# Layer 1's prompt attention with keys on partitions, four heads to a matmul and split products

## The chip, the cores and the metric

The program runs on one core of one Trainium2 chip, in one launch. The metric is the device time of that core in microseconds; the kernel before takes 1725.12 us (median of three runs, 1725.08 to 1725.94). The engines are TensorE (PE in the profile, its weight loads PEld), VectorE (DVE), ScalarE (ACT), GpSimd (POOL) and SyncE (SP). Each follows its own instruction stream, and semaphores order them.

## The reference

A prompt of 512 tokens and eight samples of one token pass two layers. Layer 0 has an attention with an indexer, layer 1 the "forgetting" attention that this change is about; a gated MLP with a short convolution follows each. The model width is 1024, with 16 query heads and 4 key heads of 64, so one key head serves a group of four query heads.

```python
def fox_attend(q, cq, qpos, k, v, ck, kpos):
    qg = q.reshape(B, Tq, N_KV_HEADS, GROUP, HEAD_DIM).astype(f32)
    logits = jnp.einsum('bqkgd,bskd->bkgqs', qg, k.astype(f32)) * (HEAD_DIM ** -0.5)
    ...
    logits = logits + (cq_ - ck_)
    causal = kpos[None, :] <= qpos[:, None]
    p = jax.nn.softmax(jnp.where(causal, logits, -jnp.inf), axis=-1)
    o = jnp.einsum('bkgqs,bskd->bqkgd', p.astype(v.dtype), v)
```

Here `c` is the running sum over tokens of the log-forget value of each head; `cq` is that of the query, `ck` that of the key. Everything is float32.

## The kernel before, in words

Activations lie with features on partitions and the 520 tokens (512 of the prompt, 8 samples) on the free axis. Large products are split: each operand is a high part in the rounded format fp32r and a low part, the remainder, and three matmuls (high by high, low by high, high by low) replace one in float32. Weights come in panels of 1 MB through four ring slots; for each half panel ScalarE writes the high part (`split_high`) and VectorE or GpSimd the low part (`split_low`).

The order on every engine is the order in which its function is written; nothing reorders it. Phases end in `phase_end`, where the four compute engines wait for each other. Layer 1's mixer has these phases:

- **The head** (`pe_head`, `act_head`, `dve_head`, `pool_head`). After the modulation GpSimd clears two tiles, loads the 0/1 selector `hsel` (`pool_fixed`), issues eight gathers of the samples' past log-forget values (`gather_logf`), waits for them and then copies the keys into `kaug`, which has 64 key features and 16 rows of summed log-forgets on its partitions. TensorE computes keys, values and the gate; VectorE (`dve_gate`) orders the past values and adds the gate's bias, ScalarE (`act_gate`) takes absolute value, exp and ln. On ScalarE the evacuation of the value tiles stands behind `act_gate`.
- **The attention** (`pe_attn`, `act_attn`, `dve_attn`, `pool_attn`, with `l` = 1). It goes over four head groups, and in each over 16 units of one query tile of 128 and one head. A unit: TensorE makes logits with queries on partitions, `w` keys wide (128 to 512), in plain float32 with 80 contraction rows, so that the selector adds the key's forget term. VectorE scales them, adds the causal mask, writes them to `Sm` and takes the maximum in one operation (L1473), then two operations on one column (L1481, L1483). ScalarE takes exp with the row sum (L1395). TensorE transposes the probabilities (L1319), ScalarE copies them (L1403), TensorE multiplies them by the values (L1328). After four heads VectorE takes the reciprocals of the four row sums (L1446), scales the outputs (L1448), and TensorE turns them (L1337). Between the units TensorE computes the next group's queries (`pe_qpart`, L1257), or in the last group turns the samples' cached keys (`pe_keys`). GpSimd makes the samples' query copies and the next weights' low half.
- **The samples' attention** (`pe_samp` and its fellows), then the output projection.

## Time and profile before

| | us |
|---|---|
| median of the runs | 1725.12 |
| span of the profiled execution, first to last instruction | 1727.8 |
| TensorE busy in it | 1564.5 |
| VectorE busy | 791.7 |
| ScalarE busy | 666.3 |
| GpSimd busy | 206.8 |

The durations shown below come from the one profiled execution, whose span is 2.7 us above the median of the runs. Its busy times are unions of what an engine did, and say nothing on whether someone waited for it; for this the timelines give in square brackets how long an engine had been idle before an instruction, and what released it. A matmul in float32 appears as two instructions, one in fp32r as one. Layer 1's attention lies at about 1010 to 1203 us of the span.

### The profile page before, as it was taken

The numbers are of one execution on the slowest core, as the hardware profiler recorded it, in microseconds if no ns is written. First come the engines' busy times: TensorE is split into PE (matmuls) and PEld (weight loads), VectorE is DVE, ScalarE is ACT, GpSimd is POOL, SyncE is SP. The second block draws the span as 40 slices with busy tenths as digits, with TensorE's granted clock in tenths as the row PEclk, the third lists the DMA queues.
The fourth block names the chain that finished last, engine by engine and source line by source line (L and its number), as shares of the span: only waits on it lengthen the run. The fifth ranks groups of instructions, "written<-read, shape, count | busy, mean of one in ns | idle before, by whom it ended". The sixth has DMA issues, their size and how long they took to land.

```text
span 1727.8 us, 30862 instructions
## 1 busy us (share of the span) xinstructions
PE 1564.5 (91%) x12129; PEld 1403.1 (81%) x12129; DVE 791.7 (46%) x1723; ACT 666.3 (39%) x1191; POOL 206.8 (12%) x313
## 2 busy tenths in 40 slices
PE   6888888989798999999999778899697999998998
PEld 4874566776497999998899767787497999997998
DVE  1437877774345333334344534443335433344344
ACT  4524334443235333334333444445225333334224
POOL 0222311111111000000000421110212000000012
PEclk9899778898898999999999988899898999999999
DMA  9337620022523455454141130003721322222121
GB/s 292 110 126 244 195 98 25 0 110 101 206 97 100 146 170 170 142 174 158 54 132 55 39 125 25 24 29 122 264 91 57 98 84 86 97 85 78 39 97 50
DMA packets 154553, 189.79 MB, mean 110 GB/s; under 512 B 6806, under 2 KB 148414, under 8 KB 150167
## 3 DMA queue, kind: packets, MB, share of 16 engines
q1 hardware_dynamic: 144930, 147.90, 26.9%
q0 software_dynamic: 5600, 36.44, 5.7%
q10 hardware_dynamic: 3936, 4.24, 0.8%
q8 instruction: 61, 1.00, 0.2%
q14 instruction: 26, 0.21, 0.0%
HBM read 183.92 MB, written 4.83 MB: 109 GB/s over the span
## 4 chain that ended last, share of the span: by engine, by line
PE 72%; issue 9%; DVE 8%; ACT 4%; DMA 3%; POOL 2%; POOLq 0%; DVEq 0%; ACTq 0%; SPq 0%; PEldq 0%
PE ps L548 54%; PE ps L1328 2%; PE ps L574 2%; PE ps L1257 2%; PE ps L1310 2%; DMA ring<-in_w_ada 2%; PE ps L1278 1%; DVE arena L1491 1%; PE ps L1546 1%; PE ps L1319 1%; PE ps L585 1%; DVE arena L1483 1%; DVE arena L1473 1%; PE ps L647 1%; ACT arena L1395 1%
## 5 line engine op out<-in xcount | busy, mean ns | idle before, releaser
L548 PE MATMUL ps<-hH,wH 128*128 128x260 f32 x2608 | 537.3, 288 | 53.2 <-DVE hL L732 26.1
L548 PE MATMUL ps<-hH,wL 128*128 128x260 f32 x2608 | 532.3, 286 | 0.0
L548 PE MATMUL ps<-hL,wH 128*128 128x260 f32 x2608 | 531.7, 286 | 0.0
L548 PEld LDWEIGHTS ps<-hH,wH 128*128 128x128 f32 x2608 | 409.7, 192 | 61.6 <-issue 59.4
L532 DVE TENSOR_TENSOR wL<-ring,wH 128x1024 fp32r<-128x1024 f32 (+1 forms) x164 | 196.2, 1198 | 532.0 <-ACT wH L526 531.8
L526 ACT ACTIVATE wH<-ring 128x1024 fp32r<-128x1024 f32 (+1 forms) x182 | 188.5, 1037 | 572.2 <-PE ps L548 552.4
L548 PEld LDWEIGHTS ps<-hH,wL 128*128 128x128 f32 x2608 | 409.1, 192 | 0.0
L548 PEld LDWEIGHTS ps<-hL,wH 128*128 128x128 f32 x2608 | 408.7, 192 | 0.0
L1395 ACT ACTIVATE arena<-arena 128x128 f32<-128x128 f32 (+3 forms) x128 | 72.2, 564 | 186.3 <-DVE arena L1477 101.7
L1310 PE MATMUL ps<-arena 80*128 (+4 forms) x256 | 101.8, 489 | 7.7 <-DVE arena L1376 2.6
L1328 PE MATMUL ps<-arena 128*128 (+1 forms) x640 | 92.0, 278 | 13.8 <-ACT arena L1403 13.2
L1328 PEld LDWEIGHTS ps<-arena 128*128 128x128 f32 x640 | 85.3, 199 | 22.0 <-issue 11.3
L1319 PEld LDWEIGHTS ps<-const,arena 128*128 128x128 f32 x320 | 43.7, 148 | 36.9 <-issue 23.3
L1875 POOL COPY arena<-arena 128x10 f32 (+1 forms) x44 | 10.0, 227 | 504.8 <-ACT arena L1789 504.8
L1257 PE MATMUL ps<-hH,wH 128*128 128x260 f32 x224 | 56.9, 340 | 11.5 <-DVE sq L1432 7.9
L1319 PE MATMUL ps<-const,arena 128*128 128x128 f32 x320 | 60.7, 288 | 2.2 <-ACT arena L1395 2.2
L1473 DVE CUSTOM_DVE_ANT_0 arena<-ps,const 128x128 f32<-128x128 f32 (+3 forms) x64 | 31.2, 488 | 65.7 <-ACT arena L1395 37.3
L1914 DVE TENSOR_TENSOR hL<-arena,hH 128x2080 fp32r<-128x2080 f32 (+1 forms) x24 | 51.4, 2142 | 19.4 <-ACT hH L1909 19.4
L574 PE MATMUL ps<-ring,cT 128*32 128x256 f32 x768 | 55.5, 422 | 5.2 <-DMA ring<-in_w_ada 4.8
L708 POOL TENSOR_TENSOR rt<-rt,sq 128x520 f32<-128x520 f32 x20 | 26.1, 1307 | 275.9 <-ACT sq L662 274.6
L1403 ACT ACTIVATE arena<-ps 128x128 f32<-128x128 f32 (+3 forms) x128 | 53.9, 421 | 8.4 <-PE ps L1319 7.8
L1310 PEld LDWEIGHTS ps<-arena 80*128 80x128 f32 x256 | 45.0, 220 | 12.3 <-issue 7.7
(297 smaller groups left out, 1827.0 us busy)
## 6 DMA issues: line engine op xcount, KB each, us to landing
ring<-in_w_ada SPq DMA_DIRECT2D x48, 1024.0 KB, 8.1
ring<-in_w_up SPq DMA_DIRECT2D x44, 1024.0 KB, 5.1
ring<-in_w_down SPq DMA_DIRECT2D x16, 1024.0 KB, 5.4
ring<-in_w_in_a SPq DMA_DIRECT2D x8, 1024.0 KB, 7.0
ring<-in_w_down SPq DMA_DIRECT2D x8, 768.0 KB, 4.6
ring<-in_w_in_b SPq DMA_DIRECT2D x6, 1024.0 KB, 5.3
ring<-in_w_o_a SPq DMA_DIRECT2D x4, 1024.0 KB, 10.1
ring<-in_w_o_b SPq DMA_DIRECT2D x4, 1024.0 KB, 10.0
```

The lines of the kernel that those rows point to most:

```text
L526: act.activation(wH[:, h, 0:nk, 0:cols], panel_view(s)[:, HK * h:HK * h + nk, 0:cols], ACT.Copy).then_inc(S("w_hi"), 1)
L532: eng.tensor_tensor(wL[:, h, 0:nk, 0:cols], panel_view(s)[:, HK * h:HK * h + nk, 0:cols], wH[:, h, 0:nk, 0:cols].bitcast(F32), ALU.subtrac ...
L548: ins = pe.matmul(ps[:, 2 * p + half, 0:HT], w[:, h, kc, t * P:t * P + P], mov[:, k0 + kc, half * HT:half * HT + HT], start=(first and kc ...
L574: ins = pe.matmul(ps[q:q + 32, bank, 0:PC], cT[:, kc, :], panel_view(s)[:, kc, :], start=(kc < 4), stop=(kc >= 4))
L1257: ins = pe.matmul(ps[:, 2 * QPAIR + half, 0:HT], w[:, h, kc, t * P:t * P + P], mov[:, HK * h + kc, half * HT:half * HT + HT], start=(h + k ...
L1310: pe.matmul(ps[:, u % 2, 0:w], qst[0:K, hh, qt * P:qt * P + P], kaug[0:K, ds(g, 1), 0:w].rearrange("p o t -> p (o t)"), start=True, stop=T ...
L1319: ins = pe.transpose(ps[:, 2 + v % 2, kb * P:kb * P + P], Pr[:, v % 2, kb * P:kb * P + P], ident)
L1328: ins = pe.matmul(ps[:, 4, hh * HD:hh * HD + HD], PT[:, v % 2, kb * P:kb * P + P], Vt[:, kb, ds(g * HD, HD)], start=(kb == 0), stop=(kb == ...
L1395: act.activation(Pr[:, u % 2, 0:w], Sm[:, u % 2, 0:w], ACT.Exp, bias=nm[:, u:u + 1], accum_out=lsum[:, u:u + 1]).then_inc(S("at_p"), 1)
L1403: act.activation(PT[:, v % 2, 0:w], ps[:, 2 + v % 2, 0:w], ACT.Copy).then_inc(S("at_pt"), 1)
L1473: dve.tensor_tensor_reduce(Sm[:, u % 2, 0:w], ps[:, u % 2, 0:w], mask, SCALE, -3e38, ALU.add, ALU.max, mx[:, u:u + 1])\
L1914: dve.tensor_tensor(hL[:, HK * h:HK * h + nk, :], gT[:, g0:g0 + nk, :], hH[:, HK * h:HK * h + nk, :].bitcast(F32), ALU.subtract)\
```

## The change

Layer 1's attention gets functions of its own; layer 0's is untouched. The logits are computed twice.

- **Logits for the maxima** (`pe_maxes`, `dve_maxes`): as before one head and one query tile at a time with queries on partitions, by two fp32r matmuls of `w` columns. VectorE takes the maximum and writes the logits into a tile that no one reads. The four maxima of a tile, with the queries' forget term, are written as a high and a low part into `topr`, TensorE turns them (`pe_top`), and VectorE multiplies them by the head selector into eight rows of `qb` (`dve_rows`).
- **Logits for the probabilities** (`pe_scores`): keys on partitions, the four heads of a query tile side by side as 512 columns. `ka` holds a key's high part twice, `kb_` its low part, 32 rows with the forget sums and 8 rows of ones; `qa` holds the query's high and low part, `qb` its high part, the selectors and the rows with the negated maximum. A third matmul adds the causal mask on the diagonal. ScalarE takes exp over 128x512 and copies the high part; the low part is made by VectorE in even steps and by GpSimd in odd ones (`low_half`).
- **Values** (`pe_values`): three fp32r matmuls of 512 columns a step, with values as the stationary operand. Beside them 64 columns of ones give the row sums in 64 partitions. `dve_norm` takes the reciprocal of these 64x512 sums and multiplies.

A group has ten steps, one for each pair of query tile and key block at or below the diagonal. `MAXES` and `TURNS` set in which steps maxima and turns are made: the last query tile's in steps 2 and 3, those of the next group's first three tiles in steps 7 to 9, those of the very first group ahead of the loop. `NEXT_Q` spreads the next queries' projection over steps 0 to 5. The arena is laid out anew for these tiles. Names in the diff as `S1("a1_mx")` are semaphores used again from layer 0, with their count so far added by `since`.

In the head, GpSimd's `pool_rows` fills the fixed parts, `pool_head` writes the keys' high parts, `dve_head` their low parts, and the forget sums are made in 32 rows.

```diff
+                if l == 1 and t < 2:
+                    dve.wait_ge(*since("k1_hi", t + 1))
+                    for half in range(2):
+                        lo, g = HD * half, 2 * t + half
+                        ins = dve.tensor_tensor(kb_[0:HD, g, :], raws[1][lo:lo + HD, t, 0:SEQ], ka[lo:lo + HD, g, :].bitcast(F32), ALU.subtract)
+                    ins.then_inc(S1("k1_lo"), 1)
...
-            pool.dma_start(qst[HD:HD + NH, :, 0:SEQ], I["hsel"]).then_inc(S("in_hsel"), 16)
-            pool.wait_ge(S("in_hsel"), 16 * (l + 1))
+                pool.dma_start(qst[HD:HD + NH, :, 0:SEQ], I["hsel"]).then_inc(S("in_hsel"), 16)
+                pool.wait_ge(S("in_hsel"), 16)
+
+        def pool_rows(pool):
+
+            in_turn(pool, pool.tensor_copy(qb[HD:96, :, :], const[HD:96, K_HS:K_HS + GR].unsqueeze(2).to_broadcast([32, GR, SEQ])))
+            in_turn(pool, pool.memset(kb_[96:P, :, :].bitcast(F32), 0.0))
+            in_turn(pool, pool.memset(kb_[96:104, :, :].bitcast(F32), 1.0))
+            pool.memset(vsplit[:, 0, :, :, 1, :].bitcast(F32), 1.0)
+            pool.memset(vsplit[:, 1, :, :, 1, :].bitcast(F32), 0.0)
+            pool.memset(top[:, :, :], 0.0)
+            pool.tensor_copy(identR[:, :], ident)
+            pool.tensor_scalar(causR[:, :], const[:, K_TRI + 384:K_TRI + 384 + P], -1.0, -NEG, ALU.add, ALU.mult).then_inc(S1("a1_fixed"), 1)
+            pool.wait_ge(*since("a1_fixed", 1))
...
-                if kind == "k":
+                if kind == "k" and l == 1:
+                    pool.wait_ge(S("gate_pe"), 1)
+                    for half in range(2):
+                        lo = HD * half
+                        ins = pool.tensor_copy(ka[lo:lo + HD, 2 * t + half, :], src[lo:lo + HD, 0:SEQ])
+                        if half == 0:
+                            in_turn(pool, ins)
+                    ins.then_inc(S1("k1_hi"), 1)
+                    pool.wait_ge(*since("k1_hi", t + 1))
+                    for half in range(2):
+                        lo = HD * half
+                        in_turn(pool, pool.tensor_copy(ka[HD - lo:P - lo, 2 * t + half, :], ka[lo:lo + HD, 2 * t + half, :].bitcast(F32)))
...
+        PAIRS = [(qt, kb) for qt in range(QT) for kb in range(qt + 1)]
+        NP = len(PAIRS)
+        FIRST = (0, 1, 3, 6)
+        MAXES = {2: ((0, 3, (0, 1)),), 3: ((0, 3, (2, 3)),), 7: ((1, 0, (0, 1, 2, 3)),), 8: ((1, 1, (0, 1, 2, 3)),), 9: ((1, 2, (0, 1, 2, 3)),)}
+        TURNS = {0: ((0, 2),), 4: ((0, 3),), 8: ((1, 0),), 9: ((1, 1),)}
+        NEXT_Q = {0: (0, 1, 2), 1: (3, 4, 5), 2: (6, 7), 3: (8, 9, 10), 4: (11, 12, 13), 5: (14, 15)}
+        PART = (slice(0, 3 * P), slice(3 * P, SEQ))
...
+        def pe_maxes(pe, g, qt, heads):
+            w, s = (qt + 1) * P, step_no(g, qt)
+            for h in heads:
+                n = GR * s + h
+                if h == 0:
+                    for name in ("a1_hi", "a1_lo", "a1_b"):
+                        pe.wait_ge(*since(name, 4 * g + (2 if qt < 3 else 4)))
+                if h == 0 and s:
+                    pe.wait_ge(*since("a1_rows", s))
+                if n >= 2:
+                    pe.wait_ge(*since("a1_md", n - 1))
+                q = slice(qt * P, qt * P + P)
+                pe.matmul(ps[:, h % 2, 0:w], qa[:, h, q], ka[:, g, 0:w], start=True, stop=False)
+                pe.matmul(ps[:, h % 2, 0:w], qb[0:96, h, q], kb_[0:96, g, 0:w], start=False, stop=True).then_inc(S1("a1_mx"), 1)
...
+        def pe_scores(pe, i):
+            g, (qt, kb) = i // NP, PAIRS[i % NP]
+            if kb == 0:
+                pe.wait_ge(*since("a1_rows", step_no(g, qt) + 1))
+            if i >= 2:
+                pe.wait_ge(*since("a1_p", i - 1))
+            out, q, k = ps[:, 2 + i % 2, :], slice(qt * P, qt * P + P), slice(kb * P, kb * P + P)
+            pe.matmul(out, ka[:, g, k], qa[:, :, q], start=True, stop=False)
+            ins = pe.matmul(out, kb_[:, g, k], qb[:, :, q], start=False, stop=(kb < qt))
+            if kb == qt:
+                ins = pe.matmul(out, identR[:, :], causR[:, :].unsqueeze(1).to_broadcast([P, GR, P]), start=False, stop=True)
+            ins.then_inc(S1("a1_s"), 1)
...
+        def pe_values(pe, i):
+            g, (qt, kb) = i // NP, PAIRS[i % NP]
+            s = step_no(g, qt)
+            if kb == 0 and s >= 2:
+                pe.wait_ge(*since("a1_n", s - 1))
+            pe.wait_ge(*since(low_sem(i), i // 2 + 1))
+            if i == 0:
+                pe.wait_ge(*since("v1_lo", 1))
+            out = ps[:, 4 + s % 2, :]
+            pe.matmul(out, values(0, kb, g), ph[:, i % 2, :], start=(kb == 0), stop=False)
+            pe.matmul(out, values(1, kb, g), ph[:, i % 2, :], start=False, stop=False)
+            pe.matmul(out, values(0, kb, g), pl[:, i % 2, :], start=False, stop=(kb == qt)).then_inc(S1("a1_o"), 1)
+        def pe_attn1(pe):
+            for n in range(16):
+                pe_qpanel(pe, 0, n)
+            pe.wait_ge(*since("a1_fixed", 1))
+            pe.wait_ge(*since("a1_ck", NKV))
+            for qt in range(3):
+                pe_maxes(pe, 0, qt, range(GR))
+                if qt < 2:
+                    pe_top(pe, 0, qt)
+            for i in range(NKV * NP + 2):
+                g, j = i // NP, i % NP
+                if i >= 2:
+                    pe_values(pe, i - 2)
+                if g == NKV:
+                    continue
+                pe_scores(pe, i)
+                for up, qt in TURNS.get(j, ()):
+                    if g + up < NKV:
+                        pe_top(pe, g + up, qt)
+                for up, qt, heads in MAXES.get(j, ()):
+                    if g + up < NKV:
+                        pe_maxes(pe, g + up, qt, heads)
+                if g + 1 < NKV:
+                    for n in NEXT_Q.get(j, ()):
+                        pe_qpanel(pe, g + 1, n)
+                elif j < 8:
+                    if j == 0:
+                        pe.wait_ge(*since("a1_raw", 2 * NKV))
+                    for m in (2 * j, 2 * j + 1):
+                        pe_keys(pe, 1, m)
...
+        def act_attn1(act):
...
+            for i in range(NKV * NP):
+                g, j = i // NP, i % NP
+                act.wait_ge(*since("a1_s", i + 1))
+                if i >= 2:
+                    act.wait_ge(*since("a1_o", i - 1))
+                act.activation(prob[:, i % 2, :], ps[:, 2 + i % 2, :], ACT.Exp, scale=SCALE).then_inc(S1("a1_p"), 1)
+                act.wait_ge(*since("a1_p", i + 1))
+                act.activation(ph[:, i % 2, :], prob[:, i % 2, :], ACT.Copy).then_inc(S1("a1_ph"), 1)
...
+        def dve_maxes(dve, g, qt, heads):
+            w, s = (qt + 1) * P, step_no(g, qt)
+            for h in heads:
+                n = GR * s + h
+                dve.wait_ge(*since("a1_mx", n + 1))
+                settle(dve)
+                dve.tensor_tensor_reduce(junk[:, 0:w], ps[:, h % 2, 0:w], const[:, K_CAU + SEQ - w:K_CAU + SEQ], SCALE, -3e38,
+                                         ALU.add, ALU.max, mxr[:, s % 2, h:h + 1]).then_inc(S1("a1_md"), 1)
+                dve.wait_ge(*since("a1_md", n + 1))
+            if h == GR - 1:
+                c = cq[:, qt, g * GR:g * GR + GR]
+                if s >= 2:
+                    dve.wait_ge(*since("a1_t", s - 1))
+                dve.tensor_tensor(mxc, mxr[:, s % 2, :], c, ALU.add).then_inc(S1("a1_c"), 1)
+                dve.wait_ge(*since("a1_c", 3 * s + 1))
+                dve.tensor_tensor(nmx, c, mxc, ALU.subtract).then_inc(S1("a1_c"), 1)
+                dve.wait_ge(*since("a1_c", 3 * s + 2))
+                dve.tensor_scalar(topr[:, s % 2, 96:100], nmx, 1.0 / SCALE, None, ALU.mult).then_inc(S1("a1_c"), 1)
+                dve.wait_ge(*since("a1_c", 3 * s + 3))
+                dve.scalar_tensor_tensor(out=top[:, s % 2, 100:104], in0=nmx, scalar=1.0 / SCALE, in1=top[:, s % 2, 96:100],
+                                         op0=ALU.mult, op1=ALU.subtract).then_inc(S1("a1_top"), 1)
+        def dve_rows(dve, g, qt):
+            s = step_no(g, qt)
+            dve.wait_ge(*since("a1_t", s + 1))
+            dve.tensor_tensor(qb[96:P, :, qt * P:qt * P + P], ps[96:P, 0, 0:P].unsqueeze(1).to_broadcast([32, GR, P]),
+                              const[96:P, K_HS:K_HS + GR].unsqueeze(2).to_broadcast([32, GR, P]), ALU.mult).then_inc(S1("a1_rows"), 1)
+        def dve_qlow(dve, g, c):
+            for half in range(2):
+                lo = HD * half
+                dve.wait_ge(*since("a1_hi", 4 * g + 2 * c + half + 1))
+                dve.tensor_tensor(qa[HD - lo:P - lo, half:GR:2, PART[c]], sq[lo:lo + HD, :, PART[c]],
+                                  qa[lo:lo + HD, half:GR:2, PART[c]].bitcast(F32), ALU.subtract).then_inc(S1("a1_lo"), 1)
+        def low_half(eng, i):
+            eng.wait_ge(*since("a1_ph", i + 1))
+            eng.tensor_tensor(pl[:, i % 2, :], prob[:, i % 2, :], ph[:, i % 2, :].bitcast(F32), ALU.subtract).then_inc(S1(low_sem(i)), 1)
+        def dve_norm(dve, g, qt):
+            s = step_no(g, qt)
+            bank, q = 4 + s % 2, slice(qt * P, qt * P + P)
+            dve.wait_ge(*since("a1_o", NP * g + (FIRST[qt] + qt + 1)))
+            v0, l0 = value_rows(g)
+            dve.reciprocal(rinv[v0:v0 + HD, :], ps[l0:l0 + HD, bank, :]).then_inc(S1("a1_r"), 1)
+            dve.wait_ge(*since("a1_r", s + 1))
+            r = rinv[v0:v0 + HD, :].rearrange("p (h t) -> p h t", h=GR)
+            o = ps[v0:v0 + HD, bank, :].rearrange("p (h t) -> p h t", h=GR)
+            for half in range(2):
+                ins = dve.tensor_tensor(OT[HD * half:HD * half + HD, 2 * g:2 * g + 2, q], o[:, half:GR:2, :], r[:, half:GR:2, :], ALU.mult)
+            ins.then_inc(S1("a1_n"), 1)
+            dve.wait_ge(*since("a1_n", s + 1))
+        def dve_attn1(dve):
...
+            for i in range(NKV * NP + 2):
+                g, j = i // NP, i % NP
+                if i < NKV * NP:
+                    for up, qt in TURNS.get(j, ()):
+                        if g + up < NKV:
+                            dve_rows(dve, g + up, qt)
+                    for up, qt, heads in MAXES.get(j, ()):
+                        if g + up < NKV:
+                            dve_maxes(dve, g + up, qt, heads)
+                    if i % 2 == 0:
+                        low_half(dve, i)
+                    if g and j == 0:
+                        dve_qlow(dve, g, 1)
+                    if g + 1 < NKV and j == 6:
+                        dve_qlow(dve, g + 1, 0)
+                k = i - 2
+                if k >= 0 and PAIRS[k % NP][0] == PAIRS[k % NP][1]:
+                    dve_norm(dve, k // NP, PAIRS[k % NP][0])
...
+            for i in range(NKV * NP):
+                g, j = i // NP, i % NP
+                if i % 2 == 1:
+                    low_half(pool, i)
...
-                pe_attn(pe, l)
+                (pe_attn, pe_attn1)[l](pe)
...
+                    pool_rows(pool)
```

On GpSimd, between the clearing of the samples' queries and the first key copies of layer 1's head, the stream of before has these rows (`in_hsel` is the selector, `logf_b` the past log-forgets):

```order
L1008 MEMSET arena 128x512
L1010 MEMSET arena 128x80
L1013 DMA arena<-in_hsel 16x4x512
L449 DMA ring<-in_cache_logf_b,idx 128x128 x8
L1028 COPY arena<-arena 64x520
L1029 COPY arena<-arena 64x520
L1030 COPY arena<-arena 128x8
```

and the stream of after these:

```order
L1070 MEMSET arena 128x512
L1072 MEMSET arena 128x80
L1080 CAST qb<-const 32x2048
L1081 MEMSET kb_ 32x2048
L1082 MEMSET kb_ 8x2048
L1083 MEMSET vp 128x8x64
L1084 MEMSET vp 128x8x64
L1085 MEMSET topr 128x256
L1086 CAST identR<-const 128x128
L1087 TENSOR_SCALAR causR<-const 128x128
L494 DMA ring<-in_cache_logf_b,idx 128x128 x8
L1105 CAST ka<-arena 64x512 x2
```

Eight operations now stand ahead of the gathers in the place of one transfer.

On VectorE, in the same head, from the weights' low halves to the gate rows (`bfb` is the gate's bias), before:

```order
L532 TENSOR_TENSOR wL<-ring,wH 128x1024 x2
L843 COPY arena<-ring 128x8x8x16
L847 TENSOR_TENSOR arena<-ps,bfb 128x64
L849 TENSOR_TENSOR arena<-ps,bfb 8x16
L851 SCALAR_TENSOR_TENSOR arena<-arena 128x80
```

and after:

```order
L577 TENSOR_TENSOR wL<-ring,wH 128x1024 x2
L1044 TENSOR_TENSOR kb_<-arena,ka 64x512 x4
L890 COPY arena<-ring 128x8x8x16
L894 TENSOR_TENSOR arena<-ps,bfb 128x64
L896 TENSOR_TENSOR arena<-ps,bfb 8x16
```

The four subtractions for the keys' low parts have been put ahead of the gate.

On VectorE inside the attention, a query tile's end in the last group of before:

```order
L1446 RECIPROCAL arena<-arena 128x4
L1448 TENSOR_TENSOR arena<-ps,arena 128x256
L427 MEMSET scrap 1x1
L1473 ISA arena<-ps,const 128x384
L1473 ISA arena 128x1
L1481 TENSOR_TENSOR arena<-arena 128x1
L1483 TENSOR_TENSOR arena<-arena 128x1
```

and steps 4 to 7 of the first group of after (`small` holds maxima, `pl` and `ph` the halves of the probabilities):

```order
L1816 TENSOR_SCALAR topr<-small 128x4
L1818 SCALAR_TENSOR_TENSOR topr<-small,topr 128x4
L1825 TENSOR_TENSOR qb<-ps,const 32x4x128
L1839 TENSOR_TENSOR pl<-arena,ph 128x512
L1847 RECIPROCAL const<-ps 64x512
L1852 TENSOR_TENSOR arena<-ps,const 64x2x128 x2
L1839 TENSOR_TENSOR pl<-arena,ph 128x512
L1833 TENSOR_TENSOR qa<-sq,qa 64x2x384 x2
L472 MEMSET scrap 1x1
L1805 ISA rt,small<-ps,const 128x128
L1805 ISA small 128x1
```

The reciprocal of 4 columns has become one of 512, and between it and the next maxima stand the low half and the next query's low part.

## Rows read from the trace of the kernel before

**Rows 1.** The page's first part: span; busy us (share) and instructions per engine

```profile
span 1727.8 us, 30862 instructions
...
PE 1564.5 (91%) x12129; PEld 1403.1 (81%) x12129; DVE 791.7 (46%) x1723; ACT 666.3 (39%) x1191; POOL 206.8 (12%) x313
```

**Rows 2.** Busy us per engine in a stretch of layer 1's prompt attention, granted clock

```profile
1080.00:1100.00 20.00, 19.60 (x129) 16.66 (x129) 8.12 (x47) 8.13 (x27) 0.00 (x0) 0.94 0.16 52
```

**Rows 3.** Timeline of GpSimd: start us, us, line, operation, count [idle before]

```profile
1070.12 1.03 POOL L1525 COPY arena<-arena 64x4 f32<-64x4 f32 x8 [35.73 <-ACT arena L1386]
1074.83 4.68 POOL L532 TENSOR_TENSOR wL<-ring,wH 128x1024 fp32r<-128x1024 f32 x2 [3.67 <-ACT wH L526]
1114.79 1.03 POOL L1525 COPY arena<-arena 64x4 f32<-64x4 f32 x8 [35.28 <-ACT arena L1386]
```

**Rows 4.** Timeline of TensorE around the phase

```profile
1001.51 0.66 PE L905 MATMUL ps<-const,arena 128*128 128x128 f32 x4 [1.54 <-ACT arena L925]
...
1010.13 0.48 PE L1257 MATMUL ps<-hH,wH 128*128 128x260 f32 x2 [2.79 <-DVEq L419]
...
1026.67 0.71 PE L1310 MATMUL ps<-arena 80*128 x4 [2.28 <-ACT arena L1386]
...
1203.45 1.13 PE L1543 MATMUL ps<-arena,const 128*128 128x512 f32 x1 [0.61 <-DVEq L419]
```

**Rows 5.** Chain of waits, 976 to 1025 us: start us, us, what

```profile
978.16 4.30 DMA arena<-in_hsel
...
982.72 1.03 POOL ring L449
...
992.03 3.84 DMA ring<-in_cache_logf_b,idx
...
996.50 0.22 DVE arena L847
...
1010.13 7.50 PE ps L1257 x48
1018.36 6.05 PE ps L1257 x48
```

**Rows 6.** Timeline of GpSimd ahead of the phase

```profile
997.11 0.62 POOL L1029 COPY arena<-arena 64x520 f32<-64x520 f32 x1
```

**Rows 7.** GpSimd by line and form: line, operation, shapes, count | busy us, mean ns

```profile
L708 POOL TENSOR_TENSOR rt<-rt,sq 128x520 f32<-128x520 f32 x20 | 26.1, 1307 | 275.9 <-ACT sq L662 274.6
...
L1012 POOL MEMSET arena<- 16x2048 f32 x1 | 1.8, 1798 | 0.1
```

**Rows 8.** VectorE by line and form

```profile
L1448 DVE TENSOR_TENSOR arena<-ps,arena 128x256 f32<-128x256 f32 x32 | 13.6, 426 | 1.1
L684 DVE RECIPROCAL rt<-rt 128x520 f32<-128x520 f32 x4 | 13.6, 3400 | 1.8 <-ACT rt L677 1.8
...
L1616 DVE COPY arena<-ps 128x512 f32<-128x512 f32 x16 | 10.5, 689 | 32.0 <-PE ps L1278 21.3 <-PE ps L1546 10.7
...
L1446 DVE RECIPROCAL arena<-arena 128x4 f32<-128x4 f32 x32 | 5.3, 166 | 14.5 <-PE ps L1328 14.4
```

**Rows 9.** ScalarE by line and form

```profile
L1395 ACT ACTIVATE arena<-arena 128x512 f32<-128x512 f32 x32 | 23.2, 726 | 55.2 <-DVE arena L1477 27.8 <-DVE arena L1483 27.5
...
L1403 ACT ACTIVATE arena<-ps 128x512 f32<-128x512 f32 x32 | 18.8, 589 | 8.4 <-PE ps L1319 7.8 <-ACT arena L1366 0.5
```

**Rows 10.** Timeline of VectorE, one maximum's operations, and beside GpSimd's split

```profile
1027.21 0.06 DVE L427 MEMSET scrap<- 1x1 f32 x1 [1.28 <-PE ps L1310]
1027.28 0.29 DVE L1473 CUSTOM_DVE_ANT_0 arena<-ps,const 128x128 f32<-128x128 f32 x1
...
1027.74 0.16 DVE L1481 TENSOR_TENSOR arena<-arena 128x1 f32<-128x1 f32 x1 [0.16 <-DVE arena L1473]
...
1075.69 1.51 DVE L1481 TENSOR_TENSOR arena<-arena 128x1 f32<-128x1 f32 x1
1077.23 2.30 DVE L1483 TENSOR_TENSOR arena<-arena 128x1 f32<-128x1 f32 x1
```

248 lines of the change are left out of this document (211 added, 37 removed), and 4 rows, old and new, of the table LATER.

## The prediction

> **What bounds the kernel now.** The page's first part gives the whole: TensorE is busy 91% of the span [rows 1]. The table by stage then shows layer 1's prompt attention, which runs from about 1010 to 1203 us: in 1080 to 1100 TensorE is busy 19.6 us of 20, VectorE and ScalarE 8.1 each [rows 2]. GpSimd's query copies, once a head group, give its period, 1070.12 to 1114.79, 44.7 us [rows 3]. So before, a group is a dense matmul stream with a small vector loop through it. Its parts: start of the phase 1010.13 [rows 5], first logits 1026.67, first work of the next phase 1203.45 [rows 4]; that is 16.5 us of start and 176.8 us for four groups. Ahead of it the chain of waits sets the end: GpSimd's memsets, the hsel transfer (4.30 us), eight gathers of past log-forgets that begin at 982.72 and have landed at 995.9, VectorE's gate rows at 996.50 [rows 5], ScalarE's gate, and TensorE, idle 1.54 us until 1001.51 [rows 4].
>
> **Part A: ahead of the phase.** GpSimd now runs ten operations between the modulation and the gathers where three stood. Removed: the hsel transfer with the waits around it, 4.9 us up to 982.72 [rows 5]. Added: a copy 32x2048, two memsets of 2048, two of 512, one of 256, a copy and a tensor_scalar of 128. A memset of 2048 took 1.80 (of 512 then some 0.5) and a copy of 520 0.62 [rows 6, 7]. So 2048/520 x 0.62 = 2.4, plus 1.0 for VectorE's two subtractions that start just ahead of it, 3.6, 1.1, 0.3, 0.15, 0.4 (the last taken at a subtraction's rate, 1.31 for 520 [rows 7]), and 0.5 of waits: 9.5 us. The gathers start 4.6 later and land at 1000.5. GpSimd's key copies stood behind the landing already (one at 997.11 [rows 6]). What is new is that VectorE's gate stands behind it: four subtractions for the keys' low parts are queued ahead of the cumulation copy and the gate rows. Behind the landing come two key copies (1.3), a subtraction pair (2 x 0.6) against GpSimd's two shifted copies (1.3) and the small one (0.2), two more copies (1.3), the last pair (1.2 to 1.9), then the gate's copy. GpSimd's 4.1 plus the last pair plus some alternation is 7. Queued behind the gate are ScalarE's evacuation of the value tiles and with it TensorE. 4.6 + 7 = 11.6, and the doubled gate copy on the cumulation's path 0.3: **+12**. Bounds: 8 if the second pair hides and nothing collides, 15 if every one of GpSimd's copies stands behind a subtraction and every subtraction behind a copy. The head's TensorE work cannot cover it, since it is through at 999.
>
> The phase's first operations (forget rows on ScalarE, VectorE and GpSimd, value split) sum to under 9 us on each engine and lie under the 14.3 us of the first query projection: nothing.
>
> **Part B: start of the phase.** Projection 14.3 us as before, 1010.13 to 1018.36 + 6.05 [rows 5]; evacuation 0.6 (as a PSUM copy of 512 [rows 9]), sem 0.1; high part of 768 elements 0.9. Then two subtractions of 768 on VectorE (0.87 each: 0.43 for 256 and 0.69 for 512 are 0.17 and 0.0010 an element, 0.94, of which the last 0.07 overlap the next [rows 8]) and two copies on GpSimd (0.92 each), which I let alternate: the maxima's first logits come at +19.7, VectorE at +20.3. A maximum costs VectorE 0.52, 0.63, 0.77, 0.89 us for 128 to 512 keys: a marker, the operation, its accumulator read and the wait to the next, as from 1027.21 to 1027.74 [rows 10], and for 512 keys with 0.69, as other PSUM operations of 512 took [rows 8], in place of 0.29. Then four tiny operations, 0.16 and a semaphore each [rows 10], 0.8; the transpose and its semaphores 0.4; the row write 32x512 from PSUM, like other PSUM reads of 512 (0.69), 0.65 to the next [rows 8]. Query tiles 0 to 2: 2.1+0.8+0.4+0.65, then 0.6+2.5+0.8+0.4+0.65, then 0.6+3.1: 12.6. The step loop on TensorE begins 1.6 before that ends; with 1.0 for a collision with GpSimd's weight split, at +32.4 against 16.5: **+15.9** (10 to 20).
>
> **Part C: the four groups.** TensorE per group: at 0.24 us per 520 columns (48 matmuls of 260 in 6.05 us, less 0.3 of drain [rows 5]) the projection is 11.5, maxima 10,240 columns 4.7, scores 12,288 columns 5.7, values 15,360 columns 7.1: 29 us. So TensorE stops being the bound. VectorE per group: maxima 4 x (0.52+0.63+0.77+0.89) = 11.2; four chains of tiny operations 3.2; four row writes 2.6; five low halves of 512 at 0.65, 3.3; query low parts 2.4; and four normalizations. The reciprocal is now over 64x512, where one of 128x520 took 3.40 and one of 128x4 0.17 [rows 8]: its price goes with the elements of a partition, so 3.35, plus two products of 256 (0.43 each) and a semaphore wait: 4.35, four times 17.4. Sum 40.1 us, of which 13.4 are the four reciprocals, where before they were four times 0.17.
>
> To this come gaps. In one group, in us from TensorE's entry into its first step: maxima done 1.6, tiny chain 2.4, rows 3.5, low half and query part 4.9, then the normalization waits for the values of the step after (5.9) and ends 10.2. TensorE arrives with the next maxima at 10.1 after two steps with three projection pieces each (2.2 us a step). Two maxima, low half, normalization: 17.0; two maxima and tiny chain 19.6; rows 20.7; low half, normalization: 25.7. TensorE stood before the transpose from 16.2 to 19.7 and so has the scores of step 6 at 25.9; exponential and copy (0.7 and 0.6 [rows 9]) bring the low half to 28.0, the last query evacuation and high part VectorE to 28.9, the alternating splits and copies the first maxima to 33.0. Then 2.1, tiny 0.8, normalization 4.4, rows 0.7; 0.6+2.5, 0.8, low 0.7, rows 0.7; 0.6+3.1: 50.0, less the 1.6: **48.4 us a period**. Here TensorE does some 7 us of work in the last 22. After a wait of 2.79 us the first 48 matmuls of its projection took 7.50 us, the next 48, warm, 6.05 [rows 4, 5]; with that once a group I add 1.6 (bounds 0 and 5, since what crawls behind a wait is also longer): 50. The first group has no normalization of a group before it: 49. The last has no next query; its key turns (an estimate of 1.0 each: 1,024 columns 0.5, four transposes as much; two a step) fill the projection's place. It runs like the others to 25.9, two steps with keys to 31, two without to 35, the odd low half on GpSimd (1.3 [rows 7]), values 0.7 and the last normalization: 42.5. Sum 191.5 against 176.8: **+14.7**.
>
> GpSimd's part is a bound of its own. In the trace two tiny VectorE operations with both inputs in SBUF took 1.51 and 2.30 us, each ending with one of GpSimd's two weight splits (4.68 us together) that began at 1074.83 [rows 3, 10]. The new step puts five low halves of 1.3, two weight splits of 2.34 and four copies a group there.
>
> The Trainium skill (SBUF — State Buffer, on the shared port pair) says that a VectorE instruction with two SBUF inputs and a GpSimd instruction that reads SBUF exclude each other, whichever starts first. The trace agrees [rows 3, 10]. Its consequence here is rival 3 below.
>
> Sum: 1727.8 (the profiled span) + 12 + 15.9 + 14.7 = 1770.4. The span stands 2.7 above the 1725.1 median of the runs, so the forecast is **1768 us**. The phases behind are the same and shift.
>
> **Rivals.**
> 1. Half of the gaps close, since TensorE and ScalarE run further ahead than my walk lets them. VectorE's own work in the loop is 36 + 40 + 40 + 31 = 147 us; 191.5 - 147 = 44.5 us are gaps; half less gives 1746. For: before, the engines interleaved with few gaps. Against: the walk's waits follow from the program's order.
> 2. Not slower: VectorE becomes a gapless stream, everything else hidden a step ahead. 1768 - 44.5 = 1723.5. It decides once less than 2 us of the 44.5 remain. Against it: each row write lies between a chain of tiny operations and the next maxima, through TensorE and back.
> 3. GpSimd and VectorE block one another: per group up to 5 x 1.3 + 2 x 2.34 = 11 us on two-input operations, of which I expect little on the path; two thirds on it, with the lower clock's 5 us bound, gives 1768 + 4 x 7.5 = 1798.
> 4. The change doesn't cost what I say: the reciprocal from PSUM at the rate of a copy (0.69 for 512 [rows 8]) would take 2.66 x 16 = 43 us away: 1725. Against: both rows of reciprocals.
>
> **How the numbers follow.** Forecast 0.60 (1750 to 1788 with the bounds of A, B and the clock), rival 1 0.17, rival 3 0.15, rival 2 0.05, rival 4 0.03. Range 1735 to 1797. A measurement here tells 0.2%, 3.5 us. Rivals 2 and 4 straddle no change: faster 0.03, same 0.04, slower 0.93.
>
> **What would show it.** The gather of log-forgets starts near 987 and VectorE's gate rows stand near 1008. First scores of a step near +32 from the phase's start. Reciprocals of 3.3 us, sixteen of them, VectorE busy over 80% in the phase and TensorE near 65% with a granted clock under 0.9. Group periods of 48 to 52 us. It is wrong if the groups' period is under 44, if the reciprocal takes under 1 us, or if the gate's rows stand before 1000.

## The result, and the profile after

The changed kernel takes 1768.15 us (median of four runs, 1765.97 to 1772.94) against 1725.53 for the kernel before on the same chip: a ratio of 1.0241, 95% interval 1.0219 to 1.0264. It is slower by 42.6 us, and the forecast was 1768. The profiled execution is the longest of the four, 1772.9 us; its span is 1771.1 us, 43.3 more than before, and the stages below are read from it.

The page's first part, after (answers to [rows 1]): share of the span by engine.

```profile
span 1771.1 us, 29816 instructions
PE 1557.1 (88%) x11849; PEld 1393.1 (79%) x11849; DVE 874.0 (49%) x1711; ACT 655.7 (37%) x1085; POOL 272.1 (15%) x364
```

TensorE is busy 7 us less than before, and VectorE 82 us more. Where the span grew is read from four marks. The first is GpSimd's first memset of the head, the second TensorE's first query matmul, the third its first scores, the fourth its first work of the samples' phase. Timelines after of TensorE (start, duration, instruction; in brackets the idle time before it and what ended it), answering to [rows 4]:

```profile
1023.20 0.61 PE L1655 MATMUL ps<-hH,wH 128*128 128x260 f32 x2 [2.79 <-DVEq L464]
...
1042.24 0.45 PE L1677 MATMUL ps<-ka,qa 128*128 128x128 f32 x1 [4.83 <-POOL qb L1892]
...
1050.13 0.48 PE L1684 MATMUL ps<-const,topr 128*128 128x128 f32 x1 [5.59 <-DVE topr L1818]
...
1060.41 0.63 PE L1694 MATMUL ps<-qa,ka 128*128 128x512 f32 x1
...
1248.74 3.99 PE L1949 MATMUL ps<-arena,const 128*128 128x512 f32 x4 [4.45 <-DVEq L464]
```

| stage | before | after | difference | forecast |
|---|---|---|---|---|
| head, from the first memset to the phase's start | 33.0 | 43.9 | +10.9 | +12 |
| phase's start to the step loop | 16.5 | 37.2 | +20.7 | +15.9 |
| step loop to the next phase | 176.8 | 188.3 | +11.5 | +14.7 |

The three give 43.1 of the 43.3; what is left is 2.2 us of later arrival at the head and 2.0 us of shorter phases behind, which cancel.

**The head.** GpSimd's timeline after (answers to [rows 5, 6]):

```profile
979.31 0.54 POOL L1070 MEMSET arena<- 128x512 f32 x1
979.90 0.17 POOL L1072 MEMSET arena<- 128x80 f32 x1
980.13 2.14 POOL L1080 CAST qb<-const 32x2048 fp32r<-32x2048 f32 x1
982.33 1.80 POOL L1081 MEMSET kb_<- 32x2048 f32 x1
984.19 1.80 POOL L1082 MEMSET kb_<- 8x2048 f32 x1
...
988.27 1.02 POOL L494 DMA_INDIRECT ring<-in_cache_logf_b,idx  x1 [0.28 <-POOL causR L1087]
...
997.47 0.95 POOL L494 DMA_INDIRECT ring<-in_cache_logf_b,idx  x1 [0.30 <-issue]
1000.00 1.28 POOL L1105 CAST ka<-arena 64x512 fp32r<-64x512 f32 x2 [1.58 <-DMA ring<-in_cache_logf_b,idx]
```

and VectorE's there:

```profile
1001.31 1.70 DVE L1044 TENSOR_TENSOR kb_<-arena,ka 64x512 fp32r<-64x512 f32 x2 [11.24 <-POOL ka L1105]
1005.11 1.70 DVE L1044 TENSOR_TENSOR kb_<-arena,ka 64x512 fp32r<-64x512 f32 x2 [2.10 <-POOL ka L1105]
1006.85 0.99 DVE L890 COPY arena<-ring 128x1024 f32<-128x1024 f32 x1
1007.76 0.21 DVE L894 TENSOR_TENSOR arena<-ps,bfb 128x64 f32<-128x64 f32 x1
```

The first gather stands at 988.27 (forecast near 987), the gate rows at 1007.76 (forecast near 1008). Counted from the first memset (977.11 before, 979.31 after) the first gather is 3.3 us later than before, the gate rows 9.1, the phase 10.9. Most of it arises behind the landing of the gathers: the gate rows stand 7.8 us behind it where they stood 0.6 behind, since the key subtractions are ahead of them and each pair waits for GpSimd.

**The start.** VectorE's timeline beside GpSimd's weight subtractions, which ran from 1045.22 to 1049.85:

```profile
1045.06 0.16 DVE L1812 TENSOR_TENSOR small<-small,arena 128x4 f32<-128x4 f32 x1
1045.25 2.32 DVE L1814 TENSOR_TENSOR small<-arena,small 128x4 f32<-128x4 f32 x1
1047.61 2.27 DVE L1816 TENSOR_SCALAR topr<-small 128x4 fp32r<-128x4 f32 x1
1049.92 0.16 DVE L1818 SCALAR_TENSOR_TENSOR topr<-small,topr 128x4 f32<-128x4 f32 x1
```

```profile
1045.22 4.63 POOL L577 TENSOR_TENSOR wL<-ring,wH 128x1024 fp32r<-128x1024 f32 x2
```

Two operations of 0.16 us took 2.3 each, and each ended with one of GpSimd's two. TensorE waited 5.59 us for the chain that they stand in, as its row at 1050.13 above shows.

**The groups.** The reciprocals in the groups of the page's fifth part, and the engines over three stretches of 20 us (columns as in [rows 2]; before, TensorE was at 19.6 of 20). The reciprocal of a query tile, its two products and the semaphore waits around them are called a normalization below.

```profile
L1847 DVE RECIPROCAL const<-ps 64x512 f32<-64x512 f32 x16 | 53.7, 3357 | 4.2 <-PE ps L1716 3.8
```

```profile
1116.00:1136.00 20.00, 17.58 (x104) 14.44 (x102) 16.60 (x29) 7.69 (x13) 3.38 (x3) 1.00 0.04 14
1136.00:1156.00 20.00, 10.47 (x34) 7.99 (x34) 13.96 (x45) 6.69 (x10) 9.21 (x13) 0.66 0.00 0
1156.00:1176.00 20.00, 19.10 (x106) 16.20 (x106) 17.03 (x38) 6.13 (x11) 6.19 (x6) 0.91 0.00 1
```

A group has two halves that take turns. In the projection half (1116 to 1136, 1156 to 1176) TensorE has the next queries to compute and both engines are well filled. In the maxima's half (1136 to 1156) TensorE is busy 10.5 us of 20, the granted clock, third number from the end, falls to 0.66, and matmuls and maxima wait for each other over two banks of PSUM. The period is read from GpSimd's query copies, 49.1 and 49.4 us (forecast 50):

```profile
1090.40 1.92 POOL L1901 COPY arena<-sq 64x4 f32<-64x4 f32 x8
1139.51 1.90 POOL L1901 COPY arena<-sq 64x4 f32<-64x4 f32 x8
1188.90 1.92 POOL L1901 COPY arena<-sq 64x4 f32<-64x4 f32 x8
```

A maxima's half on VectorE:

```profile
1143.22 0.16 DVE L1818 SCALAR_TENSOR_TENSOR topr<-small,topr 128x4 f32<-128x4 f32 x1
1143.41 3.35 DVE L1847 RECIPROCAL const<-ps 64x512 f32<-64x512 f32 x1
1146.80 0.87 DVE L1852 TENSOR_TENSOR arena<-ps,const 64x256 f32<-64x256 f32 x2
1147.70 0.70 DVE L1825 TENSOR_TENSOR qb<-ps,const 32x512 fp32r<-32x512 f32 x1
```

The row write at 1147.70 stands behind one normalization, and TensorE waits for it:

```profile
1139.66 0.45 PE L1677 MATMUL ps<-ka,qa 128*128 128x128 f32 x1 [4.48 <-DVE qa L1833]
1148.65 0.55 PE L1677 MATMUL ps<-ka,qa 128*128 128x256 f32 x1 [4.23 <-DVE qb L1825]
```

Only this one of the four normalizations lies in the maxima's half. The other three lie beside TensorE's projection, where VectorE also takes the maxima of the last query tile.

### The profile page after: what moved, and what is told of

It is laid out like the page before. It is cut to its first block, busy times and chain, and to the rows that moved or that the text cites. A ratio compares the mean times of both kernels' runs of the same rounds, so it can differ in the third digit from the quotient of the medians.

```text
span 1771.1 us, 29816 instructions
## 1 busy us (share of the span) xinstructions
PE 1557.1 (88%) x11849; PEld 1393.1 (79%) x11849; DVE 874.0 (49%) x1711; ACT 655.7 (37%) x1085; POOL 272.1 (15%) x364
## 4 chain that ended last, share of the span: by engine, by line
PE 73%; DVE 11%; issue 6%; ACT 4%; DMA 2%; POOL 2%; POOLq 0%; SPq 0%; ACTq 0%; DVEq 0%; PEldq 0%
PE ps L593 52%; PE ps L1655 2%; PE ps L619 2%; DVE const L1847 2%; DMA ring<-in_w_ada 1%; PE ps L1415 1%; PE ps L1365 1%; PE ps L1397 1%; DVE arena L1578 1%; PE ps L1344 1%; PE ps L1952 1%; PE ps L1677 1%; PE ps L630 1%; PE ps L2009 1%; PE ps L692 1%
## 5 line engine op out<-in xcount | busy, mean ns | idle before, releaser
L593 PE MATMUL ps<-hH,wH 128*128 128x260 f32 x2608 | 537.4, 288 | 52.1 <-DVE hL L777 26.3
L571 ACT ACTIVATE wH<-ring 128x1024 fp32r<-128x1024 f32 (+1 forms) x182 | 188.4, 1037 | 570.8 <-PE ps L593 551.5
L1482 ACT ACTIVATE arena<-arena 128x128 f32<-128x128 f32 (+3 forms) x64 | 36.0, 563 | 102.2 <-DVE arena L1564 101.9
L1781 ACT ACTIVATE arena<-ps 128x512 f32<-128x512 f32 x40 | 23.9, 598 | 121.7 <-PE ps L1697 71.5
L1677 PE MATMUL ps<-ka,qa 128*128 128x128 f32 (+3 forms) x64 | 30.0, 468 | 38.0 <-DVE qb L1825 17.6
L1397 PE MATMUL ps<-arena 80*128 (+4 forms) x128 | 52.5, 502 | 4.8 <-DVE arena L1463 2.6
L1847 DVE RECIPROCAL const<-ps 64x512 f32<-64x512 f32 x16 | 53.7, 3357 | 4.2 <-PE ps L1716 3.8
L1677 PEld LDWEIGHTS ps<-ka,qa 128*128 128x128 f32 x64 | 16.6, 259 | 48.4 <-issue 41.1
L1415 PE MATMUL ps<-arena 128*128 (+1 forms) x320 | 46.4, 280 | 6.4 <-ACT arena L1490 5.9
L577 POOL TENSOR_TENSOR wL<-ring,wH 128x1024 fp32r<-128x1024 f32 x18 | 42.1, 2353 | 62.9 <-ACT wH L571 62.8
L1415 PEld LDWEIGHTS ps<-arena 128*128 128x128 f32 x320 | 43.3, 202 | 10.2 <-issue 6.5
L1560 DVE CUSTOM_DVE_ANT_0 arena<-ps,arena 128x128 f32<-128x128 f32 (+3 forms) x64 | 30.9, 483 | 36.2 <-issue 36.1
```

What stands on the lines that cost most here:

```text
L571: act.activation(wH[:, h, 0:nk, 0:cols], panel_view(s)[:, HK * h:HK * h + nk, 0:cols], ACT.Copy).then_inc(S("w_hi"), 1)
L577: eng.tensor_tensor(wL[:, h, 0:nk, 0:cols], panel_view(s)[:, HK * h:HK * h + nk, 0:cols], wH[:, h, 0:nk, 0:cols].bitcast(F32), ALU.subtrac ...
L593: ins = pe.matmul(ps[:, 2 * p + half, 0:HT], w[:, h, kc, t * P:t * P + P], mov[:, k0 + kc, half * HT:half * HT + HT], start=(first and kc ...
L1397: pe.matmul(ps[:, u % 2, 0:w], qst[0:K, hh, qt * P:qt * P + P], kaug[0:K, ds(g, 1), 0:w].rearrange("p o t -> p (o t)"), start=True, stop=T ...
L1415: ins = pe.matmul(ps[:, 4, hh * HD:hh * HD + HD], PT[:, v % 2, kb * P:kb * P + P], Vt[:, kb, ds(g * HD, HD)], start=(kb == 0), stop=(kb == ...
L1482: act.activation(Pr[:, u % 2, 0:w], Sm[:, u % 2, 0:w], ACT.Exp, bias=nm[:, u:u + 1], accum_out=lsum[:, u:u + 1]).then_inc(S("at_p"), 1)
```

## The experiments

The theory to be tested: 11 us are the order in the head, 4 to 5 of the start are GpSimd's weight subtractions against VectorE's tiny operations (the rest, by the timeline and by no run of its own, are the first maxima, which now stand ahead of the loop), and the groups are set by VectorE together with the waits of the maxima. Rivals: the groups have slack on VectorE, TensorE's clock sets them, or GpSimd and VectorE block one another all through. All but the last column are microseconds between the marks above, from each kernel's profiled execution. The ratio is to the kernel before, timed beside it.

| kernel | head | start | groups | ratio, 95% interval |
|---|---|---|---|---|
| the changed kernel | 43.9 | 37.2 | 188.3 | 1.0241 (1.0219 to 1.0264) |
| e1_head | 38.2 | 38.3 | 190.0 | 1.0217 (1.0192 to 1.0243) |
| e11_keys | 31.4 | 38.3 | 191.8 | 1.0207 (1.0180 to 1.0234) |
| e3_copy | | 37.2 | 175.0 | 1.0156 (1.0132 to 1.0181) |
| e4_twice | | 37.3 | 237.8 | 1.0522 (1.0486 to 1.0557) |
| e5_lnexp | | 37.2 | 201.0 | 1.0300 (1.0273 to 1.0326) |
| e6_warm | | 38.1 | 187.0 | 1.0252 (1.0226 to 1.0278) |
| e7_nosplit | | 33.0 | 189.6 | 1.0236 (1.0209 to 1.0263) |
| e9_narrow | | 36.8 | 182.3 | 1.0202 (1.0171 to 1.0232) |
| e13_lowpool | | 37.2 | 188.4 | 1.0242 (1.0215 to 1.0268) |
| e16_latenorm | | 37.3 | 194.6 | 1.0282 (1.0257 to 1.0308) |
| e14_combo | 31.5 | 34.0 | 194.1 | 1.0196 (1.0171 to 1.0221) |
| e15_combo2 | 31.4 | 34.0 | 193.8 | 1.0185 (1.0160 to 1.0210) |

Groups whose order is that of the changed kernel came out at 188.3 (itself), 189.6, 190.0 and 191.8, so differences of one to three microseconds in that column are not read. Where the sums leave a question open, single steps are compared. These are the times from the first score matmul of one step to that of the next, in the second group:

| step | 0 | 1 | 2 | 3 | 4 | 5 | 6 | 7 | 8 | 9 |
|---|---|---|---|---|---|---|---|---|---|---|
| the changed kernel | 4.4 | 3.3 | 3.8 | 5.4 | 4.2 | 2.8 | 1.6 | 8.6 | 9.2 | 6.3 |
| e3_copy | 4.8 | 3.3 | 3.8 | 5.4 | 3.4 | 2.8 | 1.6 | 8.6 | 6.6 | 6.9 |
| e4_twice | 4.8 | 3.3 | 5.4 | 5.4 | 11.2 | 2.8 | 1.6 | 8.4 | 12.8 | 6.4 |
| e13_lowpool | 4.6 | 3.3 | 3.8 | 5.4 | 3.5 | 2.8 | 1.6 | 8.9 | 9.1 | 5.1 |
| e16_latenorm | 4.3 | 5.4 | 4.3 | 5.4 | 5.6 | 2.8 | 1.6 | 8.6 | 6.0 | 6.4 |

Steps 9 and 0 vary among groups of one kernel by up to 1.4 us, steps 1 to 8 by 0.2 or less in the first three groups of the changed kernel.

### The head: e1_head and e11_keys

```diff
                     pool_fixed(pool, l)
-                    pool_rows(pool)
...
         def pool_attn1(pool):
             K = I["cache_k_b"]
+            pool_rows(pool)
...
-                if l == 1 and t < 2:
-                    dve.wait_ge(*since("k1_hi", t + 1))
...
             if l == 1:
                 dve_gate(dve)
+                for t in range(2):
+                    dve.wait_ge(*since("k1_hi", t + 1))
+                    for half in range(2):
+                        lo, g = HD * half, 2 * t + half
+                        ins = dve.tensor_tensor(kb_[0:HD, g, :], raws[1][lo:lo + HD, t, 0:SEQ], ...
```

> The changed kernel with its head put back in order: GpSimd's eight new operations (pool_rows) stand inside the phase, and VectorE's four key subtractions stand behind the gate rows. Theory (term A: the late gathers and the subtractions queued ahead of the gate cost 11 us of the path): the gathers start 5 us earlier, the gate rows come 11 us earlier, the phase starts 11 us earlier, about 1 us is given back because GpSimd's 8.2 us of rows now delay its query copies: 1758 us (1755 to 1761). Rival (TensorE's head work or the modulation sets the phase's start, the gate's delay is shadow): 1764 to 1768.

Measured: the head fell by 5.7 of the 11 us. The gate rows came at 990.45, 12.9 us earlier from the first memset, but ScalarE's copy of the fourth product tile out of PSUM now waited for the subtractions, since it reuses a buffer that they read:

```profile
1004.38 0.60 ACT L1003 ACTIVATE arena<-ps 128x520 f32<-128x520 f32 x1 [6.76 <-DVE kb_ L1063]
```

So the theory held for the gate, and a new wait took more than half of the gain. e11_keys puts the subtractions into the middle of `dve_gate`, ahead of its wait for the cumulation.

> As e1_head, but the four key subtractions stand in the middle of VectorE's gate, in the 5.5 us that it then waited for TensorE's cumulation, instead of behind it. In e1_head ScalarE's fourth raw tile waited 6.8 us for these subtractions, and of the 13 us by which the gate rows came earlier only some 6 reached the phase's start. Theory (that wait is what kept them): the phase starts another 5 to 7 us earlier, gate rows to phase start 16 us in place of 22.5; 1761 us (1757 to 1764) against a before of 1729 on this chip. Rival (another wait at the same place takes its room, the stores' or the value tiles'): under 2 us, 1765 to 1768.

Measured: the head fell by 6.8 more, to 31.4, 1.6 below the kernel before, and TensorE's first query matmul in that execution stood at 1006.64:

```profile
1006.64 0.77 PE L1655 MATMUL ps<-hH,wH 128*128 128x260 f32 x2 [2.79 <-DVEq L464]
```

The 10.9 us of the head are therefore wholly a matter of order and place. No run moves the fills alone or the subtractions alone; the timeline above divides them, with the gathers' landing 1.9 us later and the gate rows 7.2 us further behind it. In the ratio 0.34 points of the 0.7 that 12.5 us would be are seen, and the two intervals overlap, since start and groups came out longer in both kernels. The start's 1 us fits GpSimd's fixed rows, which now lie in it; whether the groups' 2 to 3 us follow from the move or from where the clock returns stays open (below).

### The reciprocal: e3_copy, e4_twice, e5_lnexp

In e3_copy:

```diff
-            dve.reciprocal(rinv[v0:v0 + HD, :], ps[l0:l0 + HD, bank, :]).then_inc(S1("a1_r"), 1)
+            dve.tensor_copy(rinv[v0:v0 + HD, :], ps[l0:l0 + HD, bank, :]).then_inc(S1("a1_r"), 1)
```

In e4_twice:

```diff
             dve.reciprocal(rinv[v0:v0 + HD, :], ps[l0:l0 + HD, bank, :]).then_inc(S1("a1_r"), 1)
-            dve.wait_ge(*since("a1_r", s + 1))
+            dve.wait_ge(*since("a1_r", 2 * s + 1))
+            dve.reciprocal(rinv[v0:v0 + HD, :], ps[l0:l0 + HD, bank, :]).then_inc(S1("a1_r"), 1)
+            dve.wait_ge(*since("a1_r", 2 * s + 2))
```

In e5_lnexp, behind a step's exponential and copy on ScalarE:

```diff
+            act.activation(rinv[v0:v0 + HD, :], ps[l0:l0 + HD, 4 + s % 2, :], ACT.Ln).then_inc(S1("a1_r"), 1)
+            act.wait_ge(*since("a1_r", 2 * s + 1))
+            act.activation(rinv[v0:v0 + HD, :], rinv[v0:v0 + HD, :], ACT.Exp, scale=-1.0).then_inc(S1("a1_r"), 1)
...
-            dve.reciprocal(rinv[v0:v0 + HD, :], ps[l0:l0 + HD, bank, :]).then_inc(S1("a1_r"), 1)
-            dve.wait_ge(*since("a1_r", s + 1))
+            dve.wait_ge(*since("a1_r", 2 * s + 2))
```

> The changed kernel with each of the sixteen reciprocals replaced by a copy of the same shape from PSUM, which leaves the division out of the computation. Theory (VectorE's sum plus its waits sets the group period, so most of a reciprocal's 3.36 us is on the path): the copy takes 0.69, 2.66 x 16 = 43 us less work, of which three quarters shorten the path: 1736 us (1727 to 1743). Rival 1 (VectorE has gaps into which a shorter normalization falls; TensorE, ScalarE and the waits between them bound it): 1753 or more. Rival 2 (VectorE is one gapless stream): 1725 or less.

> The changed kernel with each of the sixteen reciprocals done twice over. Theory (the normalization stands between the maxima in VectorE's order and its time is on the path): 16 x 3.4 = 55 us more work, nearly all of it seen: 1820 us (1808 to 1824). Rival (VectorE has slack where the reciprocals stand, busy 75% in the phase): a quarter of each is hidden, 1768 + 27 = 1795 or less.

Measured: with 42.6 us less on VectorE the groups fell by 13.3, 31% of it; with 53.7 us more they rose by 49.5, 92%. Neither half answers to the theory alone: rival 1 of e3_copy holds downwards, the theory of e4_twice upwards. The two together say that VectorE stood close to a balance, and the steps say where. The reciprocal in the maxima's half is paid in full both ways: step 8 falls by 2.6 us with the copy and grows by 3.6 with a second reciprocal. The last one of all is paid in full too: from the last step's scores to the next phase it is 9.0 us, and 6.3 with the copy. The three beside the projection reach TensorE mainly through step 4, where it turns the maxima of the last query tile. Here is that wait in the changed kernel, and in e4_twice:

```profile
1127.15 0.33 PE L1684 MATMUL ps<-const,topr 128*128 128x128 f32 x1 [0.56 <-DVE topr L1818]
```

```profile
1141.43 0.48 PE L1684 MATMUL ps<-const,topr 128*128 128x128 f32 x1 [5.37 <-DVE topr L1818]
```

In e3_copy it is gone, and TensorE's projection takes over: step 4 is only 0.8 us shorter, and steps 1 to 3 are the same in both. So a shorter normalization gives about one of four back (the periods of e3_copy are 46.5 and 46.2, 2.9 less).

> The changed kernel with the reciprocal moved to ScalarE as exp(-ln x): a logarithm of 64x512 from PSUM (some 0.73 us) and an exponential (0.59) per query tile, in ScalarE's order behind the step's exponential and copy; VectorE keeps the two products. Theory (VectorE bound): 16 x 3.36 = 54 us leave VectorE, 16 x 1.4 = 22 go to ScalarE, which has room (37% busy); the period falls as with a copy in the reciprocal's place, less 3 us for ScalarE's later exponentials: 1738 us (1728 to 1748). Rival (ScalarE stands between logits and low halves, so each pair of operations delays the next step's exponential by 1.4 us and the gain is half): 1750 to 1762. A table load of over 1 us beside each pair would show as a third case, 1775 or more.

Measured: the third case, 12.6 us longer. The groups of ScalarE's instructions in this phase:

```profile
L1775 ACT ACT_TABLE_LOAD x16 | 20.5, 1283 | 0.3
L1777 ACT ACT_TABLE_LOAD x16 | 20.5, 1283 | 0.3
```

and its timeline:

```profile
1113.64 1.28 ACT L1775 ACT_TABLE_LOAD   x1
1114.93 0.60 ACT L1775 ACTIVATE const<-ps 64x512 f32<-64x512 f32 x1
1115.55 1.28 ACT L1777 ACT_TABLE_LOAD   x1
1116.84 0.63 ACT L1777 ACTIVATE const<-const 64x512 f32<-64x512 f32 x1
```

Each logarithm and each exponential behind it brought a load of 1.28 us, 3.8 us for a pair in place of 1.2, while VectorE waited. The Trainium skill (ScalarE: Activation LUTs, "Table sets: the hidden batching unit") has one set that holds both functions, so that the pair would need a single load. Here there were two to a pair, and the measurement decides: as this kernel was built, the gain is not to be had in this way.

### The maxima: e9_narrow

```diff
-                dve.tensor_tensor_reduce(junk[:, 0:w], ps[:, h % 2, 0:w], const[:, K_CAU + SEQ - w:K_CAU + SEQ], SCALE, -3e38,
+                dve.tensor_tensor_reduce(junk[:, 0:P], ps[:, h % 2, w - P:w], const[:, K_CAU + SEQ - P:K_CAU + SEQ], SCALE, -3e38,
```

> The changed kernel with every maximum over the last 128 keys alone, which leaves the other keys out of the maxima; TensorE's maxima logits stay whole. VectorE's operation is 0.29 us for 128 columns, 0.42, 0.56 and 0.69 for 256, 384 and 512, so 3.2 us a group and 1.6 at the start go. Theory (in the maxima's half VectorE and TensorE alternate over two banks, and the wide maxima of 384 keys lie on that chain, those of 512 in a half where VectorE is just balanced with TensorE): half of the 14.4 us: 1761 us (1757 to 1765). Rival (VectorE is the bound in both halves): all of it, 1754. Rival (TensorE's half-clock matmuls set the handshake): 1766 or more.

Measured: the groups fell by 6.0 and the start by 0.4, periods 47.5 and 47.7. Of 14.4 us taken off VectorE 6.4 were seen, near the half that the theory has. The ratio's interval overlaps that of the changed kernel, so this rests on the stages.

### TensorE's clock: e6_warm

```diff
+            for _ in range(n if g < NKV - 1 else 0):
+                pe.matmul(ps[:, 2 * QPAIR, HT:512], hH[:, 0, 0:P], hH[:, 1, 0:512 - HT], start=True, stop=True)
```

> The changed kernel with 50 idle matmuls of 252 columns a head group, where TensorE waits (16 ahead of a group's first maxima, 2 ahead of each further one, 4 ahead of each transpose), into columns that nobody reads. Theory (in the maxima's half of a group the granted clock is near its lower level, and its long matmuls stand between the handshakes): the clock in the phase rises from 0.8 to over 0.9, and 2 to 3 us a group and 2 at the start come back: 1760 us (1755 to 1765). Forecast's own size (1.6 a group): 1762. Rival (VectorE's handshake sets this half whatever TensorE's clock; the idle matmuls stand in front of waited-for ones): 1768 to 1774.

Measured: the mean granted clock of the nine slices of 20 us from 1060 to 1240 rose from 0.85 to 0.92, the groups came to 187.0, 1.3 less, and the start to 38.1, 0.9 more. The two cancel, and the time is that of the changed kernel. One slice of the maxima's half, the changed kernel and e6_warm:

```profile
1140.00:1160.00 20.00, 14.13 (x45) 10.64 (x44) 14.00 (x54) 4.35 (x6) 8.34 (x10) 0.59 0.00 0
```

```profile
1140.00:1160.00 20.00, 15.60 (x91) 14.35 (x90) 15.33 (x43) 6.97 (x12) 7.09 (x5) 0.88 0.00 1
```

The rival's time holds. Either half the clock costs little in the maxima's half, since the handshake leaves TensorE the time, or the idle matmuls took back by standing ahead of waited-for ones what the clock gave; this run shows the net alone, which is within the spread of the groups' column.

### GpSimd against VectorE: e7_nosplit, e13_lowpool

```diff
             for h in range(2):
-                split_low(pool, "q1", 1, 0, h)
+                split_none(pool, 1, h)
...
-                        split_low(pool, "q1", g + 2, 0, j - 8)
+                        split_none(pool, g + 2, j - 8)
```

Here `split_none` (e7_nosplit) keeps the waits and clears two columns. e13_lowpool:

```diff
-                    if i % 2 == 0:
-                        low_half(dve, i)
...
-                if i % 2 == 1:
-                    low_half(pool, i)
+                low_half(pool, i)
```

> The changed kernel without GpSimd's subtractions of weights (two of 128x1024 a group, 2.36 us each) in the phase, which leaves the low halves of the query weights of groups 1 to 3 out of the computation. Theory (GpSimd and VectorE block one another only where a two-input operation of VectorE meets one; in the trace 4.6 us at the phase's start, little later): first scores 33 us from the phase's start in place of 37.2, the groups 1 us each shorter: 1761 us (1758 to 1765). Rival 3 of the forecast (blocking is a large part of the phase): 1750 or less. Rival (no part): 1767 or more.

Measured: the start fell by 4.2 us, as expected, and the tiny operations were back at their size:

```profile
1043.62 0.16 DVE L1814 TENSOR_TENSOR small<-arena,small 128x4 f32<-128x4 f32 x1
1043.81 0.17 DVE L1816 TENSOR_SCALAR topr<-small 128x4 fp32r<-128x4 f32 x1
```

The groups did not get shorter (189.6). So the blocking is real and dear at one place, and the weight subtractions add nothing to the groups that is seen. In the step loop of the changed kernel VectorE's operations last longer than the lower quartile of their line and shape by 2.5 us in sum over 188.3, so other work of GpSimd can have held them up by little there. The ratio alone would not have shown the start's gain. The Trainium skill (SBUF — State Buffer, "SBUF: two separate sides") names both kinds of VectorE operation that take the port pair shared with GpSimd: those with two SBUF inputs and those in a mode that uses two ports. The stall of the `TENSOR_SCALAR`, 2.27 us with one input in SBUF, fits the second; the trace does not name the mode in which it ran.

> The changed kernel with all forty low halves of the weights on GpSimd (1.28 us each) where every second one was VectorE's (0.69). Theory (in the projection half of a group VectorE is loaded just to TensorE's time, so any work taken off it gives a little until TensorE bounds, as the copy in the reciprocal's place did): 3.4 us a group leave VectorE, the period falls from 49.3 by 1 to 1.5 us: 1763 us (1759 to 1767). Rival (the low half stands between exponential and value matmuls, and GpSimd is 0.6 us slower at each): 0 to 1 us a group longer, 1768 to 1773. Rival 3 of the forecast (GpSimd's and VectorE's two-input operations block one another): 1775 or more.

(The low halves moved are those of the probabilities, not of the weights.) Measured: 188.4 against 188.3, no change; the theory's 4 to 6 us are not there. The steps show two effects that cancel. Step 4 is 0.6 to 0.7 us shorter in each of the first three groups, as the theory has it, and 0.3 in the last. Steps 2 and 3 of the last group are 2.5 us longer: TensorE waits 2.31 us for GpSimd's low half in place of 1.42, and its granted clock then falls to the lower level, a matmul of 512 columns taking 0.63 us in place of 0.40. Between e14_combo and e15_combo2 the same pair of effects comes again, 0.6 to 0.7 us in step 4 and 2.3 us in the last group. Blocking as rival 3 has it did not come with the twenty operations.

### The order of a normalization: e16_latenorm

```diff
+                if 0 < g < NKV and j == 0:
+                    dve_norm(dve, g - 1, 2)
                 k = i - 2
-                if k >= 0 and PAIRS[k % NP][0] == PAIRS[k % NP][1]:
+                if k >= 0 and PAIRS[k % NP][0] == PAIRS[k % NP][1] and (g == NKV - 1 or j != 7):
```

> The changed kernel with one of the four normalizations of each of the groups 0 to 2, the third query tile's, moved out of the next group's maxima (step 7) into step 0 of the next group, beside TensorE's projection. Theory (the maxima's half and the projection half are two chains; the move takes 4.3 us from the first and gives them to the second, where VectorE is already loaded to TensorE's time, as doubling the reciprocals showed by costing 12.4 of 13.4 us a group): within 1 us a group of no change: 1768 us (1764 to 1771). Rival 1 (the projection half has room for it): 3 x 4.3 = 13 less, 1757 or less.

Measured: 6.2 us longer, neither case. The maxima's half did get shorter: from GpSimd's query copies to VectorE's third row write it is 17.7 us (1139.39 to 1157.12) against 20.8 (1139.51 to 1160.27). But ahead of the scores of step 2 TensorE now stood before the normalization, whose bank it needs for the next values:

```profile
1164.31 0.50 PE L1714 MATMUL ps<-ph,vp 128*128 128x512 f32 x1 [1.46 <-DVE arena L1852]
```

and the projection half got 5.6 us longer, more than the 4.3 it was given: 1.7 of them in step 1 with that wait, and 3.0 in step 4, where TensorE waited for the last tile's maxima 1.98 us in place of 0.48 (all in the third group). The second is VectorE's load there, as in e4_twice; the first, the bank, the theory missed.

### Versions that put the gains together: e14_combo, e15_combo2

Beside the edits of e11_keys, e14_combo has these, and e15_combo2 those of e13_lowpool as well:

```diff
+            pool.wait_ge(*since("a1_top", 3))
             for h in range(2):
                 split_low(pool, "q1", 1, 0, h)
...
-            for c in range(2):
-                dve_qlow(dve, 0, c)
+            dve_qlow(dve, 0, 0)
             for qt in range(3):
                 dve_maxes(dve, 0, qt, range(GR))
                 if qt < 2:
                     dve_rows(dve, 0, qt)
+            dve_qlow(dve, 0, 1)
```

> e11_keys (GpSimd's rows inside the phase, key subtractions in the middle of the gate) with two changes at the phase's start: GpSimd's subtractions of group 1's weights wait until the third tile's maxima are done, and VectorE's query low parts of the columns of the last tile stand behind the first three tiles' maxima. Theory (4.2 us of the start are the weight subtractions against VectorE's tiny operations, as leaving them out showed, and 1 us the two early low parts): first scores 33 us from the phase's start in place of 38.3, the groups as in e11_keys: 1757 us (1754 to 1760), against a before of 1727. Rival (the delayed subtractions are late for the second group's projection, and its wait takes the gain): 1760 or more.

> e14_combo with all low halves on GpSimd, the fastest version that the runs so far point to. Theory: the gains add, 1757 less 5: 1752 us (1747 to 1757), still slower than before, since neither touches the maxima's handshake between TensorE and VectorE. Rival (GpSimd's slower low halves cost): 1757 to 1762.

Measured: the start fell by 4.3 us from that of e11_keys to 34.0, and then TensorE waited for the postponed subtractions:

```profile
1047.78 0.77 PE L1655 MATMUL ps<-hH,wH 128*128 128x260 f32 x2 [2.27 <-POOL wL L577]
```

From the first scores to the next query copies it took 34.8 us where e11_keys took 31.4, so 3.3 of the 4.3 went back, as the rival said. e15_combo2 came out at 1759.5 us, in the rival's range and above the theory's 1752: its ratio of 1.0185 can't be told from the 1.0196 of e14_combo. It is the fastest version that leaves nothing out, and still 1.6 to 2.1% slower than the kernel before; no version, whole or not, came below that kernel.

## Why the prediction was right

**Part A (ahead of the phase), +12: measured +10.9.** The gate rows came 7.8 us behind the landing, so 7.2 more than before (forecast 7); the gathers, counted from the first memset, began 3.3 us later (forecast 4.6), and their landing only 1.9, since eight gathers went from first issue to landing in 11.7 us instead of 13.2. Another 1.8 arose between the gate rows and the phase's start (15.4 us, before 13.6), where the forecast had 0.3. So two terms were off, by 2.7 too much and 1.5 too little, and in part cancelled. e11_keys took all of it back by order and place alone.

**Part B (start), +15.9: measured +20.7.** First maxima on VectorE came at 19.8 us from the phase's start, forecast 20.3. The mis-sized term is "1.0 for a collision with GpSimd's weight split": it was 4.2, by e7_nosplit. Both of GpSimd's subtractions met a tiny operation, although the rows of before had shown just that pair of stalls, 1.51 and 2.30 [rows 10]. The other 1.6 is in the walk. By e7_nosplit's timeline the first maxima came 0.4 earlier than it says, but 1.9 and 2.1 us passed from a row write's start to the next maximum where it has 1.25, and the loop began 1.0 before the last maximum's end where it has 1.6.

**Part C (groups), +14.7: measured +11.5.** The reciprocal's price (3.35 forecast, 3.36 measured) and the period (50 against 49.1 and 49.4) were right. The term for the clock, 1.6 a group, was not seen in e6_warm, and without it the walk's 48.4 is 0.9 short. From first scores to first scores the groups took 48.7, 49.6, 50.3 and 39.8 us where the forecast had 49, 50, 50 and 42.5, so 2.7 of the 3.2 lie in the last group, whose walk was too long. VectorE was busy 14.8 us of 20 in the loop, 74%, and TensorE 15.6, 78%. The over 80% foretold for VectorE did not follow from the forecast's own sum, 147 us of 191.5 or 77%. TensorE's near 65% was too low: its 29 us a group were priced at the upper clock, and the mean granted in the loop was 0.84. The errors of B and C, 4.8 and 3.2, largely cancelled, as those within A did. That the total came within a microsecond is partly luck; the mechanism and the three stages' sizes are not.

**The rivals.** Rival 3 (blocking) was right in its mechanism and wrong in its place: it was seen in the start, and at 4.2 us in place of the 30 it was priced at. Rival 4 was priced wrongly: it took all 43 us of the reciprocals to be on the path. With a copy the kernel would still have been 1.3 to 1.8% slower than before, by e3_copy. Rival 2 asked for all gaps to close; the runs that took work off VectorE show TensorE's projection and the two-bank handshake below it, so even a free reciprocal leaves the change slower. Of rival 1's kind of slack there was next to none in the kernel as it stands (e4_twice), and plenty once VectorE was relieved (e3_copy). VectorE's gaps came to 48 us of 188, where the forecast had 44.5 and rival 1 half of that.

Where the expected gain went is thus: TensorE no longer bounds the phase (15.6 us of 20 where it was 19.6), and what it was relieved of came back as 20 us more before the loop can start, as a half of each group in which two engines wait for each other by turns, and as reciprocals of 512 elements a partition in place of 4, of which one in four lies in that half.

## What to carry to other kernels

A walk through the program's order on the two engines that alternate, with each duration from the nearest row, gave the period within 2%; the sums of busy time, 29 us for TensorE and 40 for VectorE against 49 measured, would not have. Test a suspected bound in both directions: a kernel at a balance loses nearly all of what is added and gains little of what is taken away. And look first for what a new operation is queued in front of: eleven microseconds here were four subtractions and eight operations that fill fixed tiles, all in the wrong place.

## What was not expected of the hardware

- A VectorE `TENSOR_SCALAR` of 128x4 with one input in SBUF took 2.27 us beside GpSimd's two-input subtraction, like the `TENSOR_TENSOR` ahead of it, and 0.17 without that subtraction (e7_nosplit).
- `RECIPROCAL` of 64x512 from PSUM took 3.36 us, of 128x520 from SBUF 3.40 [rows 8]: both 6.5 ns an element of a partition, though source and number of partitions differ.
- With the same order of work the period of a group came out between 49.1 and 50.9 us from kernel to kernel. In slices of 5 us the granted clock was back at its upper level (2.4 GHz) from 1105.4 on in the changed kernel, 4 us before the second group's first scores. In e11_keys the two slices around that group's first scores still had means of 0.79 and 0.86. The groups took 188.3 and 191.8. That the one makes the other was not tested apart, and e6_warm, with the clock up, gave 187.0.
